# Reordering the sliding-window softmax and the operand splits around it on ScalarE and VectorE

**Trace summary.** The page is one execution under the profiler, slowest core; times in us unless marked ns, Lnnn a source line. Parts: engine busy times, 40 slices in busy tenths (PEclk is TensorE's granted clock), DMA queues, the critical chain, the costliest instruction groups (busy, mean ns, idle before and its releaser), DMA issues.

```text
span 263.7 us, 5425 instructions; the slowest of 8 cores (260.1 to 263.7 us)
## 1 busy us (share of the span) xinstructions
PE 253.8 (96%) x1890; PEld 236.8 (90%) x1890; DVE 168.0 (64%) x354; ACT 103.2 (39%) x201; POOL 3.8 (1%) x15
## 2 busy tenths in 40 slices
PE   7899999969999999999999999999999999999894
PEld 7689998859999999999699999999999999997784
DVE  0189673787985660644548567778777777777623
ACT  1124001699412211140484454564564464451221
POOL 2000020000000000000000000000000000000000
PEclk9999999995999999999999999999999999999999
DMA  6999999980044804999998869999999999600002
GB/s 146 289 352 326 349 366 319 329 278 3 0 157 142 343 1 130 295 324 331 354 364 317 283 219 328 323 343 342 346 333 349 334 344 327 247 4 0 0 2 80
DMA packets 12074, 64.07 MB, mean 243 GB/s; under 512 B 1552, under 2 KB 3344, under 8 KB 4880
## 3 DMA queue, kind: packets, MB, share of 16 engines
q1 hardware_dynamic: 10512, 61.62, 68.4%
q10 hardware_dynamic: 1536, 2.10, 2.5%
HBM read 62.80 MB, written 0.52 MB: 240 GB/s over the span
## 4 chain that ended last, share of the span: by engine, by line
PE 75%; DMA 12%; SPq 7%; DVE 2%; issue 2%; ACT 2%; DVEq 0%; ACTq 0%
PE bank L687 30%; DMA slot<-x_units 12%; PE bank L602 6%; PE bank L351 5%; PE bank L352 5%; PE bank L353 5%; SPq L313 4%; PE bank L696 4%; PE bank L708 4%; PE bank L697 4%; PE bank L754 1%; PE bank L759 1%; PE bank L755 1%; PE bank L589 1%; PE bank L669 1%
## 5 line engine op out<-in xcount | busy, mean ns | idle before, releaser
L687 PEld LDWEIGHTS bank<-hT,slot 128*128 128x128 f32 x704 | 82.2, 190 | 2.6 <-issue 0.6
L687 PE MATMUL bank<-hT,slot 128*128 128x130 f32 x704 | 82.7, 275 | 0.0
L1243 DVE SCALAR_TENSOR_TENSOR conv_ab<-bank,conv,conv_ab 128x128 f32<-128x128 f32 x88 | 30.7, 349 | 21.6 <-ACT conv_ab L910 16.6
L910 ACT ACTIVATE conv_ab<-bank,conv 128x128 f32<-128x128 f32 x44 | 20.1, 456 | 18.0 <-PE bank L687 17.6
L955 DVE TENSOR_TENSOR down_lo<-slot,down_hi 128x1024 fp32r<-128x1024 f32 x22 | 26.7, 1214 | 0.0
L768 ACT ACTIVATE down_hi<-slot 128x1024 fp32r<-128x1024 f32 x22 | 23.0, 1046 | 0.8 <-DMA slot<-w_units 0.8
L768 ACT ACTIVATE part<-slot 128x512 fp32r<-128x512 f32 (+1 forms) x20 | 17.4, 875 | 8.1 <-DMA slot<-lead 8.1
L955 DVE TENSOR_TENSOR part<-slot,part 128x512 fp32r<-128x512 f32 (+1 forms) x20 | 20.1, 1005 | 0.2 <-issue 0.2
L696 PE MATMUL bank<-down_hi,g_hi 128*128 128x512 f32 x44 | 19.2, 436 | 0.1
L922 ACT ACTIVATE conv_ab<-conv_ab 128x128 f32<-128x128 f32 x22 | 6.8, 310 | 31.5 <-DVE conv_ab L1243 31.5
L358 PEld LDWEIGHTS bank<-slot,slot 128*128 128x128 f32 x160 | 18.4, 191 | 0.2
(11 more groups left out here) (216 smaller groups left out, 393.5 us busy)
## 6 DMA issues: line engine op xcount, KB each, us to landing
slot<-w_units SPq DMA_DIRECT2D x49, 1024.0 KB, 10.4
slot<-x_units SPq DMA_DIRECT2D x6, 1024.0 KB, 30.2
slot<-lead SPq DMA_DIRECT2D x4, 256.0 KB, 9.8
gains<-ln SPq DMA_DIRECT2D x1, 1024.0 KB, 9.9
slot<-xw ACTq DMA_DIRECT2D x3, 256.0 KB, 8.6
slot<-lead ACTq DMA_DIRECT2D x2, 256.0 KB, 9.3
slot<-lead SPq DMA_DIRECT2D x3, 128.0 KB, 3.7
cst_b<-cst_b_in SPq DMA_DIRECT2D x1, 324.0 KB, 24.4
```

The costliest lines, as they stand in the source:

```text
L687: last = mm(dst, w[:, part, k, :], hT[:, k, :], start=k == 0, stop=k == NK - 1)
L1243: last = V.scalar_tensor_tensor(out=c, in0=u, scalar=par[:, 2 - back:3 - back], in1=c, op0=ALU.mult, op1=ALU.add)
```

**Timings so far.**

| what | us |
|---|---|
| median of 3 runs | 264.23 (264.15 to 264.4) |
| profiled execution, its own time | 265.33 |
| span of that execution on its slowest core, core 5 | 263.7 |
| spans of cores 0 to 7 | 260.9, 260.1, 262.7, 260.9, 260.1, 263.7, 261.5, 260.9 |
| mean granted TensorE clock of cores 0 to 7 | 1.000, 0.997, 0.993, 1.000, 1.000, 0.987, 0.997, 0.998 |
| PE, DVE, ACT busy on core 5 | 253.8, 168.0, 103.2 |

**Computes.**

```python
scores = jnp.einsum('bnikgd,bnjkd->bnkgij', qc, kb) * (ATT_HEAD_DIM ** -0.5)
scores = jnp.where(valid[None, :, None, None, None, :], scores, NEG_INF)
m = jnp.maximum(scores.max(-1, keepdims=True), sink)
e = jnp.exp(scores - m)
probs = e / (e.sum(-1, keepdims=True) + jnp.exp(sink - m))
out = jnp.einsum('bnkgij,bnjkd->bnikgd', probs, vb)
```

**Modification.** DVE's maxima of the three groups of scores are taken one after the other, with the scaling, the sinks and the negation done once for groups 0 and 1 together and once for group 2, ahead of the first remainder. The difference from the sink (`rest`) gets a semaphore of its own. ACT splits `xT0`, does all exponentials, and then splits `xT1` and `xT2`; a small Exp, put ahead of the first split, loads the table while ACT waits for data. DVE takes the second `xT` remainder behind the normalisation, and the third `x` remainder after product 3 instead of product 1.

```diff
 (ACT)
-            for j in range(PRE_T // 2):
+
+            A(newton[:, 0:1], ones_rms[:, 0:1], ACT.Exp)
+
+            def tall_split(j):
                 split_hi(tall_hi[f"xT{j}"], f"xT{j}").then_inc(x_hi_s, 1)
+
+            tall_split(0)
...
             def exps(n, src, dst, rows, blocks):
                 act.wait_ge(a_max, n + 1)
+                act.wait_ge(a_rest, n // 2 + 1)
...
             exps(2, bank(0), probs_h, GROUP * HALO, KV_HEADS)
+            for j in range(1, PRE_T // 2):
+                tall_split(j)
 (DVE)
-            def att_max(n, scores, snk, rows, blocks):
-                s = scores[0:rows, :].rearrange("p (b k) -> p b k", k=P)
-                top, neg, rest = (stat[0:rows, n, j, 0:blocks] for j in (0, 1, 3))
-                own(V.reduce_max(top, s, AX.X))
+            def row_max(n, scores, rows, blocks):
+                own(V.reduce_max(stat[0:rows, n, 0, 0:blocks], scores[0:rows, :].rearrange("p (b k) -> p b k", k=P),
+                                 AX.X))
+
+            def both(j):
+
+                return stat[:, 0:2, j, :], stat[0:GROUP * HALO, 2, j, 0:KV_HEADS]
+
+            def att_max():
+
+                sinks = sink.unsqueeze(1).to_broadcast([P, 2, 4]), sink_h
+                for top, snk in zip(both(0), sinks):
+                    own(V.scalar_tensor_tensor(out=top, in0=top, scalar=HEAD ** -0.5, in1=snk, op0=ALU.mult,
+                                               op1=ALU.max))
                 settle()
-                own(V.scalar_tensor_tensor(out=top, in0=top, scalar=HEAD ** -0.5, in1=snk, op0=ALU.mult, op1=ALU.max))
-                settle()
-                own(V.tensor_tensor(rest, snk, top, ALU.subtract))
-                settle()
-                V.tensor_scalar(neg, top, -1.0, None, ALU.mult).then_inc(a_max, 1)
+                for neg, top, count in zip(both(1), both(0), (2, 1)):
+                    V.tensor_scalar(neg, top, -1.0, None, ALU.mult).then_inc(a_max, count)
+                for rest, snk, top in zip(both(3), sinks, both(0)):
+                    V.tensor_tensor(rest, snk, top, ALU.subtract).then_inc(a_rest, 1)
...
-            tall_lo(0)
             dve.wait_ge(small_s, 16)
             dve.wait_ge(a_score, 1)
...
-            att_max(0, bank(1), sink, P, 4)
+            row_max(0, bank(1), P, 4)
             dve.wait_ge(a_score, 2)
-            att_max(1, bank(2), sink, P, 4)
+            row_max(1, bank(2), P, 4)
             dve.wait_ge(a_score, 3)
-            att_max(2, bank(0)[:, 0:256], sink_h, GROUP * HALO, KV_HEADS)
-            tall_lo(1)
+            row_max(2, bank(0)[:, 0:256], GROUP * HALO, KV_HEADS)
+            settle()
+            att_max()
+            tall_lo(0)
             for e in range(2):
                 att_normalise(e, probs[:, e, :, :], P, 4)
             att_normalise(2, probs_h[0:GROUP * HALO, :, :], GROUP * HALO, KV_HEADS)
 
+            tall_lo(1)
             tall_lo(2)
             flat_lo(0)
...
-                if t < 2:
-                    flat_lo(t + 1)
+                if t in (0, 3):
+                    flat_lo(1 + t // 3)
```

More of the change, by code:

```diff
@@ L253, in build @@
         r_score, r_decayed = sem("r_score"), sem("r_decayed")
-        a_score, a_max, a_exp, a_prob, a_pT, a_pT_s, a_y, a_mix = (
-            sem("a_" + n) for n in ("score", "max", "exp", "prob", "pT", "pT_s", "y", "mix"))
+        a_score, a_max, a_rest, a_exp, a_prob, a_pT, a_pT_s, a_y, a_mix = (
+            sem("a_" + n) for n in ("score", "max", "rest", "exp", "prob", "pT", "pT_s", "y", "mix"))
         kx_done, kx_s, own_done, own_s, st_done, st_s = (
```

**Outcome.** The kernel now needs 1.1% less time.

The changed kernel takes 261.62 us in the median, against 264.3 us for the kernel before, timed beside it. The ratio is 0.989, with a 95% interval of 0.9861 to 0.992. The predicted time was 260.8 us, in a range of 259.4 to 262.7 us. The profiled execution after took 261.24 us (265.33 before).

A forecast was written before the change was run, and what follows sets the result against it. PE was taken to bound the kernel except for a hole; core 5 gains 2.28 + 2.5, about 4.8 us, but the slowest core only about 3.5, so median 264.23 gives 260.7; predicted 260.8 us, range 259.4 to 262.7.

The forecast's parts named there:

- Both waits go, because the probabilities are early: Between values' projection and transposes of the probabilities on core 5: PE's waits of 1.42 and 0.86 us vanish, 2.28 us.
- The clock comes back with them, worth 2.5 us on core 5: Behind the hole, core 5's clock stays up instead of 0.52 for 5.30 us of work, giving back 2.5 us.
- The other cores gain less, and one of them then sets the time, core 3 at 259.6 to 260.2 us: Core 5 falls 4.8 us to about 258.9; core 3, idling only 0.73 us there, falls from 260.9 to 259.6 to 260.2.
- The wait of the fifth key product: In the key products: putting off the third remainder should remove a wait for DVE, 0.6 us on core 4.
- The gain reaches the end: After this stage: later loads are released by PE's progress, so the gain should last to the kernel's end; no separate size.
- From 263.7 us of span to the median: Whole kernel: the slowest core's gain of about 3.5 us, 263.7 to 260.2, taken off the median 264.23 gives 260.7.
- The table load as a part of the chain: In the chain leading to PE's hole on core 5: a 1.28 us table load is taken out; no separate gain.

**Why the prediction was right.**

**The main cause.** TensorE bounds this kernel, and before the change it stood idle between the values' projection and the transposes of the probabilities, for 2.28 us on the slowest core (1.42 + 0.86), after which the chip granted it 0.52 of its clock (the 1.2 GHz level nearly throughout) for 5.3 us. The chain of that trace leads back from the wait through the exponentials and a table load to a loaded unit that lands at 51.6 us (20.41 + 31.21), because ScalarE did the exponentials behind that unit's split (start, duration, what):

```profile
20.41 31.21 DMA slot<-x_units
...
51.71 0.12 ACT xT_hi L768
...
53.64 1.28 ACT L821
...
58.68 0.70 DVE probs L1080
```

The change has the probabilities ready 4.3 us before TensorE asks, the idle time is gone on all eight cores, and the granted clock there is 1.00. Counted from the start of the last 48 matmuls of the values to the transposes of the keys, the slowest core went from 34.54 us (45.98 to 80.52) to 28.85 us (46.55 to 75.40). The slowest span fell from 263.7 to 259.5 us, and the median time from 264.3 to 261.62 us, ratio 0.989 (0.9861 to 0.992).

**Both waits go, because the probabilities are early.** Right. The waits of 1.42 and 0.86 us are not in the trace after the change; the last probabilities are ready at 53.7 us, and TensorE begins with the first ones at 57.02 us.

**The clock comes back with them, worth 2.5 us on core 5.** Right. From the first key product to the transposes of the keys core 5 took 19.68 us before (60.84 to 80.52) and 17.20 us after (58.20 to 75.40). Some 0.8 us more came back between the first transpose of probabilities and the first key product, which the forecast left out: the second half of the transposes had run at half clock as well (0.50 from 59.4 to 60.5 us). The mechanism is shown apart from the change: with an empty wait of 4.0 us put back at this place the granted clock behind it fell to 0.57 on core 0, and with the same wait filled with useless matmuls it stayed at 1.00; the key products ended 2.04 us sooner for doing more work in between. On core 1 it fell to 0.72 only, and the same work took 19.92 us against 18.40 us. The Trainium skill, in the page TensorE: Matmul & The Clock Gate, section "What's actually happening", says that idleness of the array lowers its clock to 1.2 GHz; the traces here agree (0.52 on core 5 before the change, 0.57 behind the empty wait). How much idle time does it is not fixed: before the change core 2 had two waits, of 0.86 and 0.31 us, and was granted 0.68 behind them, while core 6 had 0.32, 0.86 and 0.31 us and kept 1.00.

**The other cores gain less, and one of them then sets the time, core 3 at 259.6 to 260.2 us.** Right in kind, and slightly better than forecast: core 3 ended at 259.4 us and all eight between 258.2 and 259.5 us. Core 5 was to fall to 258.9 us, below the others; it ended at 259.5 us, level with core 7 as the last. The wait of the fifth key product, 0.4 to 0.6 us on the cores that had kept their clock, went as forecast; with the move of the third remainder alone in the kernel before, the way from the last transposes of probabilities to those of the keys took 17.50 us on core 0, against 18.23 us without it.

**The gain reaches the end.** Nearly. Core 5 gained 5.69 us between the start of the values and the keys, but as it began the values 0.57 us later, its keys came 5.1 us sooner (80.52 to 75.40), and it ended only 4.2 us sooner. From the keys to the end it took 184.1 us, where it had taken 183.2; core 3 took 183.5 for 183.1. The trace shows a new wait of TensorE for the last gated tile (1.04 us on core 5, 0.47 us on core 7) and ScalarE waiting for `down` weights, 5.9 us in three waits on core 5, where it had waited 0.8 us in one before. On core 5 the chain leads from the new wait back to such a load, which lands at 227.51 us. So TensorE seems to have moved ahead of the weight stream, and to pay a part of the gain back in waits for loads. That reading was not put to a run.

**From 263.7 us of span to the median.** This step was mis-sized. The prediction took the 3.5 us that the slowest span was to lose (263.7 to 260.2) off the median; they were read from the profiled execution, which at 265.33 us was 1.1 us over the median before. From profiled execution to profiled execution the fall was 4.1 us, from median to median 2.7 us. So the predicted 260.8 us was 0.8 us too low, inside its range. That it came so close is in part luck: had the fall of the slowest span been forecast right (4.2 us and not 3.5), the same step would have given 260.0 us.

**The table load as a part of the chain.** This reason for the early probabilities was weak, which did no harm to the sum, as it had no term of its own there. The chain of waits named a table load of 1.28 us on ScalarE, which the change takes out. With nothing but that load moved away, VectorE still began the normalisation when its second remainder ended (56.59 us, against 56.64 before), and the last probabilities came 0.4 us earlier; and the whole change without the early load still had them ready 3.1 us before they were needed. VectorE's queue, with maxima behind one remainder and the normalisation behind another, was as long as ScalarE's, and the chain showed only the one that ended last.

**What stays open.** How much of the 2.7 us is the idle time, how much the clock and how much the third remainder could not be timed apart, since only one stage of the experiments is comparable. Whether VectorE's new order alone, with the exponentials behind all three splits, would have closed the wait was not run. By an estimate from the traces it would not: with only the table load moved, the exponentials behind the splits ended at 57.3 us, so that with 0.9 us of normalisation the last probabilities come at about 58.2 us, while TensorE on core 5, without its waits, would have wanted them at about 57.4 us (46 us plus 10.5 us of values and 1.0 us of transposes). Why one core kept its clock behind a longer wait than another that lost it is open too.

**What to carry to other kernels.**

When a chain of waits runs through one engine, look at the other engine that feeds the same consumer: here the load that the chain named was worth 0.4 us of its 1.28, because VectorE's queue ended at almost the same time, and the reordering of both queues closed the wait. Work that a bounding engine needs soon goes ahead of work that it needs later, on every helper engine; the measure of success is how early the result lies ready (4.3 us here; with the table load left in the chain it was still 3.1 us, and no wait came back). A short wait on TensorE can cost more than its length when the clock falls behind it (2.28 us of waiting were part of 5.69 us lost on core 5), and differently on each core, so read the granted clock of all cores before pricing it.

**What the runs showed of the hardware.**

An idle wait of 4.0 us on TensorE cost 1.5 to 2.1 us on top of its length by the clock behind it, on the two cores that had full clock until then, and useless matmuls in the wait saved that (20.52 against 18.41 us for the same work on core 0, 19.92 against 18.40 us on core 1). Waits of 1.17 us in sum were enough on one core (granted 0.68 behind them), and 1.49 us were not on another (1.00). A table load took 1.28 us in every trace; the Trainium skill, in the page ScalarE: Activation LUTs, section "What ACT_TABLE_LOAD costs", has about the same for the instruction. It adds a further drain for every switch of about the same length; in the changed kernel without the early load, the first exponential started right behind the load, at 50.31 us (49.02 + 1.28), and in the kernel before, on core 5, the load began at 53.64 us, right behind the split that ended at 53.62 us, and the first exponential followed at 54.93 us, so no such drain shows on either side of the load.
